# Retrieval scores, five tiles of the residual stream and two tiles' sums kept in SBUF; attention scores negated; gather rings of 8 and 8

## Chip, cores and metric

One core of a Trainium2 chip runs the whole kernel. Times are device microseconds of one execution; the number compared is the median of the runs.

## What is computed

One layer over 1024 tokens of width 1024, all float32. For a token block h:

```python
u = rmsnorm(h, mix_norm)
y = concat(window_attention(u), ssd_scan(u), chunk_attention(u))   # projections by w_in
h = h + y @ w_out
u = rmsnorm(h, ffn_norm)
q = (u @ w_query).reshape(seq, 8 heads, 2 halves, 128)
sc = einsum(q, sub_keys)                    # 128 keys for each half
top 16 of each half -> 16 x 16 sums -> best 16 pairs -> 128 experts of 16384 per token
h = h + sum_e gelu(u . expert_u[e]) * softmax(best)[e] * expert_v[e]
h = h + sigmoid(rmsnorm(h) @ w_gate) * (p @ w_proj)
```

The two attentions subtract the row's maximum (window attention: also over a learned sink) ahead of the exponential. The retrieval reads 128 rows of 4 KB from expert_u and 128 from expert_v for every token, picked by index: 2048 gathers of 128 rows (512 KB) each.

## The kernel before

The sequence is cut into eight tiles of 128 tokens, and these into four groups of two. The **front** of a group (`front_steps`, L201) is norm, projections, both attentions, the scan, output projection and second norm; the query projections and scores (`query_steps`, L193) follow it. The **retrieval** goes by slots: slot n (`slot_steps`, L234) gathers u row-block n (tile n//128, expert n%128) on POOL, takes its dot products on DVE (`dot`, L1703), and gathers the value block n - 44 (`BEHIND`). Four value blocks at a time (`Q`) are summed by PE (`values`, L2147) into two PSUM banks. After 128 slots the sum is added to the tile (`add_values`, L1721). The gate stage (`gate_steps`, L264) of a tile comes at slot 740 and later.

All engines run the same list, `whole_program` (L326): front of group 0 and two query units first (`before_slots`, L288), then the slots with the fronts of groups 1 to 3 spread over slots 11 to 726 (`FRONT_SPANS`, L278), by the costs of `PACE`. Each engine takes its own steps of it in that order and waits on semaphores alone.

**Rings.** u blocks land in `u_ring` of RU = 7 places, value blocks in `v_ring` of RV = 12. When the front's memory comes free (`front_gone`, L917), from slot 735 and value block 696, the rings grow by MORE_U = 6 and MORE_V = 4. POOL waits for u_free (one per dot) and v_free (one per four value blocks) before it gathers into a used place (L932, L946):

```python
elif RV <= n < GROW_V:
    pool.wait_ge(k.v_free, (n - RV) // Q + 1)
```

**Scores.** ACT copies the scores of a unit (two heads) from PSUM into `sc` (L1219); SP stores them to HBM (`keep_scores`, L792) and loads them by heads into `s_in` (`scores_in`, L798), two heads ahead. DVE's `top` (L1650) takes 16 of each half in place (L1644 to L1648), then 16 pairs, and the indices (L1684) on which the gathers wait. Heads k are worked in slots 16(k - 2) to 16(k - 1).

**Residual stream.** After the second norm SP stores both tiles of a group to HBM (L782) from `h`, and loads each into `tile_io` (L815) ahead of its own 128 slots. The tile with its values added is stored to `after` (L882) and loaded into `hg` for the gate stage (L832).

**Attention scores.** DVE adds the bias to the scores in PSUM and takes the maximum in one instruction (L1471 for the window, L1505 for the chunks), negates it in a second (L1476, L1509), and ACT takes exp(score - maximum) (L1071, L1087).

Of the kernel before, what the change touches and what calls it, by code (L numbers as in the profile page):

```python
# [12 lines left out]
P = 128  # L13
# [28 lines left out]
RU, RV, Q = 7, 12, 4  # L42
STEPS = P // Q

MORE_U, MORE_V = 6, 4
GROW_U, GROW_V = 735, 696
# [154 lines left out]
def front_steps(g):  # L201
# [18 lines left out]
    return out + [("n2_t", t, half) for t in tiles_of(g) for half in range(2)]  # L220
# [13 lines left out]
def slot_steps(n):  # L234
# [211 lines left out]
class Trunk:  # L446


    def __init__(self, nc, ctx, io):
# [48 lines left out]
        self.a_max = sb("a_max", [P, GT, A_HEADS])  # L498
# [3 lines left out]
        self.c_max = sb("c_max", [P, GT, C_HEADS])  # L502
# [22 lines left out]
        self.sc = in_yT(1024, 1024).rearrange("p (b n) -> p b n", n=UNIT)  # L525
# [42 lines left out]
        self.u_more = [cut(10240 + b * D, D) for b in range(4)] + [cut(19968 + (MORE_V + b) * D, D) for b in range(MORE_U - 4)]  # L568
# [8 lines left out]
        self.s_in = sb("s_in", [P, 2, 2 * PK])  # L577
# [3 lines left out]
        self.cand = sb("cand", [P, TOPK, TOPK])  # L581
# [4 lines left out]
        self.hot = sb("hot", [P, 2 * TOPK, TOPK])  # L586
        self.halves = sb("halves", [P, 2, TOPK])
# [15 lines left out]
        self.scores = dram("scores", (TILES * PH, P, 2 * PK))  # L603
# [9 lines left out]
        for g in range(GROUPS):  # L613
# [17 lines left out]
        self.sc_here = [sem(f"scores{b}_in") for b in range(2)]  # L631
        self.hg_in = [sem(f"hg{b}_in") for b in range(2)]
        self.h_in = [sem(f"h{b}_in") for b in range(2)]
        self.tile_here = [sem(f"tile{b}_in") for b in range(2)]
        self.h_out = [sem(f"h{b}_out") for b in range(2)]
        self.sc_out = [sem(f"scores{b}_out") for b in range(2)]
        (self.consts_in, self.row_in, self.consts_made, self.a_dist, self.ext_made,
         self.ext_out, self.skew_out, self.skew_cut, self.far_made, self.a_bias_full, self.sub_here, self.rows_ready,
         self.qk_ready, self.zeroed, self.steps_made, self.row_gain_in, self.act_link, self.dve_link, self.w_free, self.n1_root,
         self.n1_rs, self.xn_full, self.sq_sum, self.rooted, self.hn_full, self.a_neg_full, self.a_p_full, self.se_full, self.se_exp,  # L640
         self.pv_done, self.c_neg_full, self.c_p_full, self.yn_root, self.yn_rs, self.yn_full, self.bn_root, self.bn_rs, self.bn_full,
# [6 lines left out]
            "consts_in row_in consts_made a_dist ext_made "  # L648
            "ext_out skew_out skew_cut far_made a_bias_full sub_here rows_ready "
            "qk_ready zeroed steps_made row_gain_in act_link dve_link w_free n1_root "  # L650
            "n1_rs xn_full sq_sum rooted hn_full a_neg_full a_p_full se_full se_exp "
            "pv_done c_neg_full c_p_full yn_root yn_rs yn_full bn_root bn_rs bn_full "
# [15 lines left out]
    def u_slot(self, n):  # L668
# [6 lines left out]
        return self.u_ring[:, slot - MORE_U, :], self.u_in[slot - MORE_U], (GROW_U // RU + turn) * 16 + 16  # L675

# [34 lines left out]
def sync_program(nc, sp, k, io):  # L711
# [58 lines left out]
    def before_out(g):  # L770

        copied(("y_t", "b", g * GT + GT - 1, 1))
        for lt in range(GT):
            sp.dma_start(k.h[:, lt, :], rows(x, g * GT + lt)).then_inc(k.h_in[lt], 16)
# [14 lines left out]
    def score_no(t, u):  # L789
# [1571 lines left out]
```

## Time and profile before

| what | us |
|---|---|
| median of 3 runs | 3656.58 (3655.03 to 3668.95) |
| profiled execution | 3662.75 |
| its span, first to last instruction | 3661.0 |
| busy: PE, DVE, POOL, ACT | 2561.8, 2195.1, 1968.2, 823.1 |
| DMA | 1291.23 MB, mean 353 GB/s |

The span is that of the profiled execution. Shares of busy time are averages over stages that differ: read the stretches. A wait put down to "remote" is one for which no record of the releasing instruction fits.

### The profile page before, as it was taken

How to read it: one execution, taken by the hardware profiler on the slowest of the kernel's cores; microseconds unless marked ns; L12 is line 12 of the kernel's file. 1: busy time of each engine (PE TensorE's matmuls, PEld its weight loads, DVE VectorE, ACT ScalarE, POOL GpSimd, SP SyncE). 2: the span in 40 equal slices, each digit the busy share in tenths (PEclk: the TensorE clock that was granted, in tenths of full speed). 3: DMA queues.
4: the chain of work that ended last, by engine and by line, in shares of the span. 5: the costliest groups of instructions: out<-in, count | busy, mean ns of one | idle time of the engine just before them, and what ended most of it. 6: DMA issues, size and time to landing. Idle time of an engine off the chain costs nothing.

```text
span 3661.0 us, 34248 instructions
## 1 busy us (share of the span) xinstructions
PE 2561.8 (70%) x11010; PEld 1234.6 (34%) x11010; DVE 2195.1 (60%) x5390; ACT 823.1 (22%) x2006; POOL 1968.2 (54%) x2064
## 2 busy tenths in 40 slices
PE   8998767877878667657768768676773546554556
PEld 5754345433334444222233445232331111111111
DVE  1346756666556766486566566676655667665740
ACT  3432233222122222221122222231111111011110
POOL 0002544556555545556655555566656766666764
PEclk9899887778989777878889776778986777776777
DMA  4437998899999999989999898999999999999996
GB/s 176 149 132 291 380 345 322 298 363 366 420 418 420 363 340 323 358 317 398 420 418 420 335 361 317 343 362 384 420 398 418 413 373 383 397 379 382 391 364 253
DMA packets 352232, 1291.23 MB, mean 353 GB/s; under 512 B 39048, under 2 KB 61744, under 8 KB 333368
## 3 DMA queue, kind: packets, MB, share of 16 engines
q0 software_dynamic: 294912, 1073.87, 75.5%
q1 hardware_dynamic: 57144, 215.17, 15.2%
q8 instruction: 91, 1.49, 0.1%
q14 instruction: 85, 0.70, 0.0%
HBM read 1268.28 MB, written 24.15 MB: 353 GB/s over the span
## 4 chain that ended last, share of the span: by engine, by line
PE 28%; DVE 21%; issue 14%; another core or an unknown queue 14%; DMA 10%; POOL 8%; ACT 5%; SPq 0%; POOLq 0%; DVEq 0%; ACTq 0%
DVE u_ring L1709 8%; DMA u_ring<-peer_u,idx_u 6%; PE ps L2165 5%; PE ps L1894 5%; PE ps L2098 5%; POOL v_ring L950 4%; POOL u_ring L936 3%; DMA v_ring<-peer_v,idx_v 3%; PE ps L2013 2%; PE ps L2087 2%; DVE front L1709 2%; PE ps L1981 2%; PE ps L2005 1%; PE ps L1991 1%
## 5 line engine op out<-in xcount | busy, mean ns | idle before, releaser
L936 POOL DMA_INDIRECT u_ring<-peer_u,idx_u x889 | 852.6, 959 | 1107.5 <-DVE dots L1709 539.0
L1709 DVE CUSTOM_DVE_ANT_0 u_ring<-u_ring,ps 128x1024 f32<-128x1024 f32 x889 | 1061.8, 1217 | 271.3 <-DMA u_ring<-peer_u,idx_u 161.3
L950 POOL DMA_INDIRECT v_ring<-peer_v,idx_v x940 | 902.8, 960 | 438.3 <-issue 266.6
L2165 PE MATMUL ps<-v_ring,spread 128*32 128x512 f32 x3760 | 710.1, 794 | 432.8 <-DMA v_ring<-peer_v,idx_v 249.8
L1894 PE MATMUL ps<-front 128*128 128x512 f32 x1024 | 465.2, 608 | 21.7 <-issue 20.4
L2165 PEld LDWEIGHTS ps<-v_ring,spread 128*32 128x32 f32 x3760 | 144.4, 132 | 827.7 <-issue 821.5
L1894 PEld LDWEIGHTS ps<-front 128*128 128x128 f32 x1024 | 194.9, 194 | 284.1 <-issue 283.6
L2098 PE MATMUL ps<-front 128*128 128x512 f32 x512 | 235.7, 608 | 29.5 <-issue 28.0
L2013 PE MATMUL ps<-front 128*128 128x256 f32 x768 | 194.9, 410 | 6.2 <-issue 5.8
L1709 DVE CUSTOM_DVE_ANT_0 front<-front,ps 128x1024 f32<-128x1024 f32 x135 | 160.7, 1218 | 55.6 <-DMA front<-peer_u,idx_u 41.5
L2013 PEld LDWEIGHTS ps<-front 128*128 128x128 f32 x768 | 155.1, 207 | 48.5 <-issue 26.1
L2196 PE MATMUL ps<-front 128*128 128x512 f32 x256 | 134.1, 680 | 44.1 <-issue 33.7
L936 POOL DMA_INDIRECT front<-peer_u,idx_u x135 | 129.5, 959 | 53.6 <-issue 39.3
L2098 PEld LDWEIGHTS ps<-front 128*128 128x128 f32 x512 | 96.8, 193 | 165.8 <-issue 164.5
L2165 PE MATMUL ps<-front,spread 128*32 128x512 f32 x336 | 83.9, 841 | 93.1 <-DMA front<-peer_v,idx_v 52.4
L2087 PE MATMUL ps<-front 128*128 128x512 f32 x256 | 124.1, 643 | 32.0 <-issue 32.0
L1505 DVE CUSTOM_DVE_ANT_0 front<-ps,front 128x640 f32<-128x640 f32 (+2 forms) x64 | 42.1, 658 | 131.7 <-PE ps L1981 86.7
L950 POOL DMA_INDIRECT front<-peer_v,idx_v x84 | 78.9, 940 | 56.7 <-remote 33.8
L1247 ACT ACTIVATE front<-ps,consts 128x128 f32<-128x128 f32 x200 | 55.3, 383 | 215.1 <-remote 182.1
L1991 PE MATMUL ps<-ident,front 128*128 128x128 f32 x240 | 53.1, 359 | 70.6 <-ACT front L1087 63.8
L1981 PE MATMUL ps<-front 64*128 64x128 f32 x480 | 88.0, 341 | 13.1 <-ACT front L1075 5.0
L2196 PEld LDWEIGHTS ps<-front 128*128 128x128 f32 x256 | 54.3, 218 | 127.0 <-issue 118.0
(259 smaller groups left out, 3114.3 us busy)
## 6 DMA issues: line engine op xcount, KB each, us to landing
front<-weight_blocks SPq DMA_DIRECT2D x140, 1024.0 KB
v_ring<-peer_v,idx_v POOLq DMA_INDIRECT x940
u_ring<-peer_u,idx_u POOLq DMA_INDIRECT x889
front<-x SPq DMA_DIRECT2D x16, 512.0 KB
scores<-front SPq DMA_DIRECT2D x32, 256.0 KB
s_in<-scores SPq DMA_DIRECT2D x64, 128.0 KB
front<-c_bias_all SPq DMA_DIRECT2D x32, 192.0 KB
front<-keys_turned SPq DMA_DIRECT2D x4, 1024.0 KB
```

Of the source, the lines that this page charges most:

```text
L936: nc.gpsimd.indirect_dma_start(row, None, io["peer_u"][0], bass.IndirectOffsetOnAxis(ap=k.idx_u[:, t % 2, j:j + 1], axis=0)).then_inc(here ...
L950: nc.gpsimd.indirect_dma_start(row, None, io["peer_v"][0], bass.IndirectOffsetOnAxis(ap=k.idx_v[:, m % 2, column:column + 1], axis=0)).the ...
L1247: act_fn(dst[:, c, :], ps[:, c * P:(c + 1) * P], ACT.Copy, scale=gains[:, c:c + 1]).then_inc(copied_, 1)
L1709: nc.vector.tensor_tensor_reduce(out=row, in0=row, in1=k.un_ps, scale=1.0, scalar=0.0, op0=ALU.mult, op1=ALU.add, accum_out=k.dots[:, t % ...
L1894: last = mm(ps, k.uT[:, half * WCH + c, cols(t)], w[:, c, :], start=(half == 0 and c == 0), stop=(half == 1 and c == WCH - 1))
L1981: last = mm(ps[:, n * P:(n + 1) * P], k.qT_c[side, i // 2, cols(t)], k.kT_c[side, i // 2, kt % 6, :], start=True, stop=True)
L1991: last = turn(ps[:, j * P:(j + 1) * P], k.c_logits[:, (first + n) % 2, at:at + P], ident)
L2013: last = mm(ps[:, 0:NG], w[:, j, c % 2 * P:(c % 2 + 1) * P], k.uT[:, j, :], start=(j == 0), stop=(j == DCH - 1))
L2087: last = mm(ps, k.uT[:, c, cols(t)], w[c // WCH][:, c % WCH, :], start=(c == 0), stop=(c == DCH - 1))
L2098: last = mm(ps, k.yT[:, k.o_chunks[part] + j, cols(t)], w[:, j, :], start=(part == 0 and j == 0), stop=(part == 3 and j == WCH - 1))
L2165: last = mm(k.acc_ps[32 * j:32 * j + 32, half * 512:(half + 1) * 512], centres[:, at:at + 32], row[:, half * 512:(half + 1) * 512], start= ...
L2196: last = mm(ps[:, half * 512:(half + 1) * 512], k.fT[:, c, :], k.wg[:, c, half * 512:(half + 1) * 512], start=(c == 0), stop=(c == DCH - 1))
```

## The change

- The scores stay in SBUF: `scores` holds two tiles' scores (8 heads x 256), ACT writes them there and `top` reads and overwrites them in place. ACT's copy for tile t waits until DVE has taken the same heads of tile t - 2. The HBM buffer, `sc`, `s_in`, the SP steps `q_s` and `s_in` go.
- Tiles 0 and 1 keep their stream in `tile_io`; tiles 2, 4 and 6 are copied by ACT from `h` to `tile_io` in a new step `hold`, at the end of the group's front. Tiles 3, 5 and 7 go through HBM as before.
- The sums of tiles 5 and 6 are written to `kept`, in the front's memory, and the gate stage works on them there.
- Queries and the sink are scaled by -1, the biases change sign, DVE takes the minimum in place of the maximum, ACT uses scale -1; the negating instructions L1476 and L1509 go.
- `cand` shares memory with `hot`. The rings become 8 and 8, growing by 4 and 4 at slot 736 and value block 696.
- At the start, head 0's selection stands ahead of the second query unit, and `un` of tile 0 behind it.

```diff
-RU, RV, Q = 7, 12, 4
+RU, RV, Q = 8, 8, 4
-MORE_U, MORE_V = 6, 4
-GROW_U, GROW_V = 735, 696
+MORE_U, MORE_V = 4, 4
+KEPT = 2
+GROW_U, GROW_V = 736, 696
...
-    return out + [("n2_t", t, half) for t in tiles_of(g) for half in range(2)]
+    return out + [("n2_t", t, half) for t in tiles_of(g) for half in range(2)] + [("hold", g * GT)] * (g > 0)
+
+def through_hbm(t):
+    return t >= GT and t % GT > 0
...
-    if k + 1 < TILES * PH and s == 8:
-        out.append(("s_in", k + 1))
-    if t < LAST and h == 6 and s == 8:
+    if t < LAST and h == 6 and s == 8 and through_hbm(t + 1):
         out.append(("un_in", t + 1))
...
 def before_slots():
-    out = front_steps(0) + query_steps(0, [0]) + [("un_in", 0), ("s_in", 0), ("s_in", 1), ("un", 0)] + query_steps(0, [1])
-    for k in range(2):
-        out += [("top", k, i) for i in range(6)] + [("g_exp", k), ("g_norm", k)]
-    return out + [("s_in", 2)]
+    tops = [[("top", k, i) for i in range(6)] + [("g_exp", k)] for k in range(2)]
+    return (front_steps(0) + query_steps(0, [0]) + [] + tops[0] + query_steps(0, [1])
+            + [("un", 0)] + tops[1] + [("g_norm", 0), ("g_norm", 1)])
...
-        self.sc = in_yT(1024, 1024).rearrange("p (b n) -> p b n", n=UNIT)
-        self.u_more = [cut(10240 + b * D, D) for b in range(4)] + [cut(19968 + (MORE_V + b) * D, D) for b in range(MORE_U - 4)]
+        self.u_more = [cut(10240 + b * D, D) for b in range(MORE_U)]
+        self.kept = [cut(19968 + (MORE_V + b) * D, D) for b in range(KEPT)]
-        self.s_in = sb("s_in", [P, 2, 2 * PK])
+        self.scores = sb("scores", [P, 2, PH, 2 * PK])
-        self.cand = sb("cand", [P, TOPK, TOPK])
         self.hot = sb("hot", [P, 2 * TOPK, TOPK])
+        self.cand = self.hot[:, 0:TOPK, :]
...
+    def h_of(self, t):
+        return self.tile_io[:, t, :] if t < GT else self.h[:, t % GT, :]
+    def sum_of(self, t):
+        return self.kept[t - LAST + KEPT] if LAST - KEPT <= t < LAST else self.hg[:, t % 2, :]
...
     def keep_tiles(g):
-        for t in tiles_of(g):
+        for t in filter(through_hbm, tiles_of(g)):
             sp.wait_ge(k.un_full, t + 1)
-            sp.dma_start(rows(k.stream, t), k.h[:, t % GT, :]).then_inc(k.h_out[t % GT], 16)
+            sp.dma_start(rows(k.stream, t), k.h_of(t)).then_inc(k.h_out, 16)
...
-        elif kind == "add" and at[0] < LAST:
+        elif kind == "add" and at[0] < LAST - KEPT:
             sp.wait_ge(k.sum_full, at[0] + 1)
             sp.dma_start(rows(k.after, at[0]), k.tile_io[:, at[0] % 2, :]).then_inc(k.after_out, 16)
...
     def front_gone():
+        pool.wait_ge(k.tile_held, GROUPS - 1)
+        pool.wait_ge(k.h_out, 16 * (GROUPS - 1))
         for lt in range(GT):
             b = k.bank["q_s", LAST - GT + 1 + lt, QUERY_UNITS - 1]
             pool.wait_ge(k.copied[b.place], b.done)
-            pool.wait_ge(k.h_out[lt], 16 * GROUPS)
-            pool.wait_ge(k.sc_out[lt], 16 * GROUPS * QUERY_UNITS)
...
+    def hold(t):
+        copied(("o", t // GT, 1, 0))
+        act.wait_ge(k.after_out, 16 * (t - 1))
+        act_fn(k.tile_io[:, t % 2, :], k.h_of(t), ACT.Copy).then_inc(k.tile_held, 1)
...
     def q_s(t, u):
         _, ps, copied_ = filled(("q_s", t, u))
-        o = t // GT * QUERY_UNITS + u
-        if o:
-            act.wait_ge(k.sc_out[t % GT], o * 16)
-        act_fn(k.sc[:, t % GT, :], ps, ACT.Copy).then_inc(copied_, 1)
+        if t >= 2:
+            act.wait_ge(k.scores_taken, (t - 2) * PH + 2 * u + 2)
+        act_fn(k.scores[:, t % 2, 2 * u:2 * u + 2, :], ps.rearrange("p (h n) -> p h n", h=2), ACT.Copy).then_inc(copied_, 1)
...
         nc.vector.tensor_tensor_reduce(
-            out=k.c_logits[:, o % 2, 0:n], in0=ps[:, 0:n], in1=k.c_bias[:, i % 2, C_KEYS - n:], scale=1.0, scalar=NEG,
-            op0=ALU.add, op1=ALU.max, accum_out=k.c_max[:, lt, i:i + 1]).then_inc(copied_, 1)
-        dve.wait_ge(copied_, b.done)
-        ts(k.c_neg[:, lt, i:i + 1], k.c_max[:, lt, i:i + 1], -1.0, None, ALU.mult).then_inc(k.c_neg_full, 1)
+            out=k.c_logits[:, o % 2, 0:n], in0=ps[:, 0:n], in1=k.c_bias[:, i % 2, C_KEYS - n:], scale=1.0, scalar=-NEG,
+            op0=ALU.add, op1=ALU.min, accum_out=k.c_neg[:, lt, i:i + 1]).then_inc(copied_, 1)
...
     def add_values(t):
         dve.wait_ge(k.v_free, (t + 1) * STEPS)
         dve.wait_ge(k.un_kept, t + 1)
+        if t == LAST - KEPT:
+            dve.wait_ge(k.tile_held, GROUPS - 1)
...
         if t < LAST:
-            tt(k.tile_io[:, t % 2, :], k.acc_ps, k.tile_io[:, t % 2, :], ALU.add).then_inc(k.sum_full, 1)
+            place = k.sum_of(t) if t >= LAST - KEPT else k.tile_io[:, t % 2, :]
+            tt(place, k.acc_ps, k.tile_io[:, t % 2, :], ALU.add).then_inc(k.sum_full, 1)
```

## Rows read from the trace of the kernel before

**Rows 1.** The page's head and its part 1: busy us (share of span) x instructions.
```profile
span 3661.0 us, 34248 instructions
PE 2561.8 (70%) x11010; PEld 1234.6 (34%) x11010; DVE 2195.1 (60%) x5390; ACT 823.1 (22%) x2006; POOL 1968.2 (54%) x2064
```

**Rows 2.** Stretch, length, busy (x count) of PE, PEld, DVE, ACT, POOL; PEclk, DMA, GB/s.
```profile
361.00:900.00 539.00, 392.20 (x1805) 221.23 (x1806) 363.80 (x915) 153.36 (x393) 292.93 (x305) 0.79 0.91 344
900.00:1200.00 300.00, 246.10 (x1024) 112.84 (x1022) 182.43 (x446) 75.07 (x168) 169.77 (x178) 0.92 1.02 419
...
2800.00:3560.00 760.00, 428.37 (x1570) 125.95 (x1572) 486.54 (x1142) 105.35 (x249) 511.19 (x532) 0.71 0.99 387
```

**Rows 3.** Timeline of PE and of POOL: start, us, engine, line, [idle before <- releaser].
```profile
2917.74 3.63 PE L2165 MATMUL ps<-v_ring,spread 128*32 128x512 f32 x16 [6.04 <-DMA v_ring<-peer_v,idx_v]
...
2948.88 0.94 POOL L950 DMA_INDIRECT v_ring<-peer_v,idx_v  x1 [6.27 <-remote]
...
3047.86 0.94 POOL L936 DMA_INDIRECT front<-peer_u,idx_u  x1 [0.30 <-issue]
```

**Rows 4.** Waits, total us, times, longest: 361 to 2720, 2500 to 2800, 2800 to 3560.
```profile
POOL u_ring L936 <- DVE dots L1709: 518.4, 190, 12.9
...
POOL v_ring L950 <- remote: 65.8, 28, 4.6
POOL v_ring L950 <- PE ps L2165: 26.7, 12, 10.3
...
POOL front L936 <- DMA scores<-front: 12.8, 1, 12.8
...
POOL v_ring L950 <- remote: 56.1, 15, 6.3
...
POOL front L950 <- remote: 33.8, 9, 5.5
...
POOL v_ring L950 <- PE ps L2165: 6.9, 2, 6.6
```

**Rows 5.** Timeline of the start, 300 to 320 us.
```profile
301.06 0.60 ACT L1219 ACTIVATE front<-ps 128x512 f32<-128x512 f32 x1 [0.40 <-PE ps L2124]
...
309.12 0.29 DVE L1644 MAX8 top<-s_in 128x8 f32<-128x128 f32 x1
...
319.46 1.09 POOL L936 DMA_INDIRECT u_ring<-peer_u,idx_u  x1 [314.01 <-DVE idx_u L1684]
```

**Rows 6.** DMA issues in 900 to 1200 us: count, KB each.
```profile
scores<-front SPq DMA_DIRECT2D x8, 256.0 KB
...
stream<-front SPq DMA_DIRECT2D x2, 512.0 KB
...
s_in<-scores SPq DMA_DIRECT2D x6, 128.0 KB
tile_io<-stream SPq DMA_DIRECT2D x1, 512.0 KB
```

**Rows 7.** Timeline of one chunk attention item; waits of ACT over the span.
```profile
1363.52 0.15 DVE L1509 TENSOR_SCALAR c_neg<-c_max 128x1 f32<-128x1 f32 x1
...
1363.70 0.83 ACT L1087 ACTIVATE front<-front,c_neg 128x640 f32<-128x640 f32 x1 [2.12 <-DVE c_neg L1509]
...
ACT front L1087 <- DVE c_neg L1509: 129.8, 44, 7.6
...
ACT front L1071 <- DVE a_neg L1476: 93.0, 25, 9.2
```

**Rows 8.** Timeline of SP and ACT from 2600 to 2622 us.
```profile
2602.43 0.33 SPq L882 DMA_DIRECT2D after<-tile_io  x1
...
2620.53 0.60 ACT L1208 ACTIVATE front<-ps 128x512 f32<-128x512 f32 x1 [2.32 <-PE ps L2109]
```

**Rows 9.** Timeline of the tail: the last gather and PE's last step on it.
```profile
3624.51 0.94 POOL L950 DMA_INDIRECT v_ring<-peer_v,idx_v  x1 [0.30 <-issue]
...
3630.86 3.35 PE L2165 MATMUL ps<-v_ring,spread 128*32 128x512 f32 x16 [3.07 <-DMA v_ring<-peer_v,idx_v]
```

More of the change, by code:

```diff
@@ L810, in stream_in @@
     def stream_in(t):
[L812 to L813 removed]
+        sp.wait_ge(k.h_out, 16 * (t // GT))
+        if t < LAST:
             sp.wait_ge(k.after_out, 16 * (t - 1))
[L815 removed]
+        else:
+            sp.wait_ge(k.sum_full, t - 1)
+        sp.dma_start(k.tile_io[:, t % 2, :], rows(k.stream, t)).then_inc(k.tile_here, 16)
     def gate_weights():
@@ L837, in store @@
             sp.wait_ge(k.g_done, t + 1)
-            sp.dma_start(rows(k.out, t), k.hg[:, t % 2, :]).then_inc(k.stored, 16)
+            sp.dma_start(rows(k.out, t), k.sum_of(t)).then_inc(k.stored, 16)
             return
@@ L980, in n1 @@
     def n1(g):
-        if g:
-            for lt in range(GT):
-                act.wait_ge(k.h_out[lt], 16 * g)
-        else:
+        if g >= 2:
+            act.wait_ge(k.tile_held, g - 1)
+            act.wait_ge(k.h_out, 16 * (g - 1))
+        if g == 0:
             chain.link(act_fn(k.ms[:, 0:1], k.eps[:], ACT.Sqrt, bias=k.eps[:, 0:1], scale=1.0))
@@ L1079, in a_o @@
         part = k.a_sink[:, t % GT, :]
-        act_fn(part, part, ACT.Exp).then_inc(k.se_exp, 1)
+        act_fn(part, part, ACT.Exp, scale=-1.0).then_inc(k.se_exp, 1)
     def c_s(g, half, n):
@@ L1084, in c_s @@
         o, lt = (g * 2 + half) * 8 + n, t % GT
-        act.wait_ge(k.c_neg_full, o + 1)
+        copied(("c_s", g, half, n))
         part = k.c_logits[:, o % 2, 0:len(c_keys(t)) * P]
-        act_fn(part, part, ACT.Exp, bias=k.c_neg[:, lt, i:i + 1], accum_out=k.c_sum[:, lt, i:i + 1]).then_inc(k.c_p_full, 1)
+        act_fn(part, part, ACT.Exp, bias=k.c_neg[:, lt, i:i + 1], scale=-1.0, accum_out=k.c_sum[:, lt, i:i + 1]).then_inc(k.c_p_full, 1)
     def x_copy(g, c):
@@ L1281, in g_root @@
             copied(("g_mm", t - 1))
-        chain.link(act_fn(k.g_square, k.hg[:, t % 2, :], ACT.Square, accum_out=k.g_ms[:, 0:1]))
+        chain.link(act_fn(k.g_square, k.sum_of(t), ACT.Square, accum_out=k.g_ms[:, 0:1]))
         root(k.g_ms[:, 0:1], D).then_inc(k.g_root, 1)
@@ L1350, in scalar_program @@
             n2_t(*at)
+        elif kind == "hold":
+            hold(*at)
         elif kind == "q_t":
@@ L1647, in sixteen_best @@
         chain.link(nc.vector.max(vals[:, 8:16], scratch))
-        chain.link(nc.vector.max_index(idx[:, 8:16], vals[:, 8:16], scratch))
+        return nc.vector.max_index(idx[:, 8:16], vals[:, 8:16], scratch)
     def top(kk, step):
         if step < 2:
+            t, head = divmod(kk, PH)
             if step == 0:
-                dve.wait_ge(k.sc_here[kk % 2], (kk // 2 + 1) * 16)
-            part = k.s_in[:, kk % 2, step * PK:(step + 1) * PK]
-            sixteen_best(k.top[:, step, :], k.top_i[:, step, :], part, part)
+                copied(("q_s", t, head // 2))
+            part = k.scores[:, t % 2, head, step * PK:(step + 1) * PK]
+            last = sixteen_best(k.top[:, step, :], k.top_i[:, step, :], part, part)
+            if step:
+                last.then_inc(k.scores_taken, 1)
+            else:
+                chain.link(last)
         elif step == 2:
+            dve.wait_ge(k.scores_taken, kk + 1)
             chain.link(nc.vector.tensor_copy(k.top_f[:], k.top_i[:]))
-            chain.link(tt(k.cand[:], k.top[:, 0, :].unsqueeze(2).broadcast_to([P, TOPK, TOPK]),
+            chain.link(tt(k.cand, k.top[:, 0, :].unsqueeze(2).broadcast_to([P, TOPK, TOPK]),
                           k.top[:, 1:2, :].broadcast_to([P, TOPK, TOPK]), ALU.add))
@@ L1723, in add_values @@
         dve.wait_ge(k.un_kept, t + 1)
+        if t == LAST - KEPT:
+            dve.wait_ge(k.tile_held, GROUPS - 1)
+            dve.wait_ge(k.h_out, 16 * (GROUPS - 1))
+            for lt in range(GT):
+                filled(("q_s", LAST - GT + 1 + lt, QUERY_UNITS - 1))
         if t < LAST:
-            tt(k.tile_io[:, t % 2, :], k.acc_ps, k.tile_io[:, t % 2, :], ALU.add).then_inc(k.sum_full, 1)
+            place = k.sum_of(t) if t >= LAST - KEPT else k.tile_io[:, t % 2, :]
+            tt(place, k.acc_ps, k.tile_io[:, t % 2, :], ALU.add).then_inc(k.sum_full, 1)
             return
@@ L2183, in g_t @@
             at = (half * 4 + c) * P
-            last = turn(ps[:, c * P:(c + 1) * P], k.hg[:, t % 2, at:at + P], ident)
+            last = turn(ps[:, c * P:(c + 1) * P], k.sum_of(t)[:, at:at + P], ident)
         last.then_inc(filled, 1)
```

105 lines of the change are left out of this document (42 added, 63 removed).

## The prediction, made before the changed kernel was run

> **What bounds the kernel now.** First the page's head [rows 1]: a span of 3661.0 us, in which no engine is busy all the time. The profiled execution took 3662.75 us; the median of the runs is 3656.58, so I take 6.2 us off any sum made against this execution. Then the busy time by stretches [rows 2]. The retrieval gathers begin at some 320 us and the rest of the program beside them falls into three kinds of stretch. In 900 to 1200 us (and alike in 1700 to 2000 and 2500 to 2800) the DMA engines are busy all the time and move 419 GB/s: there the transfers are the bound, weight blocks and gathers together. In 361 to 900 and 1200 to 1700 (attention and scan of a group) they move some 344 GB/s: a chain over PE, DVE and ACT paces the slots. In 2800 to 3560 it is 387 GB/s, and POOL is the one to look at: 532 gathers, each 0.94 us and a gap of 0.30 us behind it [rows 3], make 532 x 1.245 = 662 us, and the waits of its own in that stretch [rows 4] are 56.1 + 33.8 + 6.9 = 96.8 us. That is 759 of the 760 us. So in the last third POOL's issue plus its waits ahead of the value rows (L950) is the whole time.
>
> What are these waits? The reader should look at [rows 3]. PE's step that reads a set of value rows has its last matmuls recorded up to 2917.74 + 3.63 = 2921.37, yet POOL, which stands before the gather that needs this step's rows back (counted from the start of the program it is value row 764, whose place held row 748), goes on only at 2948.88. Its wait is put down to nobody's record. I read it as a v_free signal that comes up to 27.5 us after the matmuls. Whatever makes it late, the ring's depth is what covers it.
>
> **The change, part by part.** All sums are in us, minus is a gain.
>
> *Start.* ACT has tile 0's first scores at 301.06 + 0.60 = 301.66, but DVE takes the first top-16 only at 309.12, after the scores and the tile have gone through HBM and back [rows 5]. With the scores in SBUF, and un(0) moved behind head 0, DVE begins at 301.7. The first gather, now at 319.46 [rows 5], comes 7.5 earlier, and with it every slot: -7.5.
>
> *Bytes.* Gone are 32 stores of 256 KB and 64 loads of 128 KB of scores (16.8 MB), five stores and five loads of the stream and two of each for the sums (14 x 0.524 = 7.3 MB): 24.1 MB. At the 419 GB/s of a dense stretch [rows 2] that is 57.5 us, which bounds their worth from above. What they are worth depends on where they lie. In the dense stretch shown there are 8 score stores, 6 score loads, one of the two stream stores and the tile load that go [rows 6]: 2.10 + 0.79 + 0.52 + 0.52 = 3.93 MB. The other two dense stretches list the same counts. 3 x 3.93 = 11.8 MB at 419 GB/s is 28.2. In the attention stretches and the last third the DMA isn't at its level of 419, so I cost the other 12.3 MB at nothing there; if that were wrong they'd be worth up to 29 more. Taken: -28.2. SP's queue loses these issues too; it waits for the rest as before.
>
> *Start of the large rings.* POOL waits 12.8 once for the last score store before it may use the front's memory [rows 4]. Now it waits for ACT's copy, which is some 10 us earlier. Between 0 and -12.8, as DMA is busy there; the middle: -6.
>
> *Negated scores.* c_neg (L1509) starts at 1363.52 and the exponential at 1363.70 [rows 7]: 0.18 per item goes; a pair of window A is alike. ACT waited for these 44 and 25 times, so at most 69 x 0.19 = -13; PE's queue is beside it with other work, I take half: -7. Minimum for maximum in the same DVE instruction, and the signs, cost nothing: the same instructions run.
>
> *hold.* Three ACT copies of 1024 columns; a copy of half that takes 0.60 [rows 5]: up to +3.6, on an engine that is busy a fifth of the time: 0. They wait for the store of tile t-2's sum. The tightest is the last: that store is issued at 2602.43, the copy would stand behind the turned tile's copies at 2620.5 [rows 8], 18 us later, so it hides; if the cover went, gelu, spreading and idx_v copies queue behind it on ACT and PE's value steps behind those. The new wait of q_s is for the top-16 of two tiles back; its tightest place is tile 7's last unit, one slot behind the head that frees it: up to one slot, 3 us, taken 0.
>
> *Rings.* The u ring goes from 7 to 8 places (13 to 12 at the end), the v ring from 12 to 8 (16 to 12 at the end). Value rows are given back by fours. POOL issues u row n and then v row n-44, so with R places it may be at slot n when PE's step of slot n-R+3 has signalled: PE may lie 9 slots behind now and 5 then; at the end 13 and 9. From a signal to the next signal that depends on it: three more slots of POOL, 3 x 2.49 = 7.5, then from the issue of a gather to its matmuls 3630.86 - 3624.51 = 6.35, then 3.35 of matmuls [rows 9]: 17.2. Between these stand, at 8 places, two steps; a slot takes 300/89 = 3.37 in the dense stretch (178 gathers [rows 2], two a slot), so 2 x 4 x 3.37 = 27, and the ring is deep enough on average and short when PE or the signal is 10 late. At the end a slot is 760/266 = 2.86: 16 places give four steps, 45.7, and 17.2 + 27.5 = 44.7 just fits: this is why today's waits are short. 12 places give 34.3, and such a late signal costs 10.4.
>
> Price at the end: today 15 + 9 + 2 = 26 waits. Each can grow by the four places' gathers, 8 x 1.245 = 10.0: up to 260. Below it is 0, and a gain is excluded as the v ring only gets shorter and POOL has next to no other wait there that could shrink. Between, I take a quarter, +65: POOL delayed by one wait meets the next late signal later as well, so only what exceeds the rows' slack is paid again. Price in 361 to 2720: today 28 + 12 = 40 waits, 92.5 in all, so 0 to 400; but POOL waits 518.4 for dots there [rows 4], spare time in which a later v gather disappears. Near the low end: +25. The longer u ring can only turn some of those waits into earlier data that nobody is short of: 0. Tail after the last dot: POOL reaches the ring's end four gathers earlier, 0 to +5: +4.
>
> On the 6.35 us: the Trainium skill ("DMA: Bandwidth & Descriptors", section "Anatomy of one DMA — SWDGE (gpsimd) path") puts one such DMA at 2.0 us plus bytes over 436e3, an estimate of 3.2 us for 512 KB. The row is twice that, with the gather queue loaded, and the measurement decides; by the page's figure the loop is 14 us, the ring terms would shrink to some +60, and the sum to about +10.
>
> **Sum:** -7.5 - 28.2 - 6 - 7 + 65 + 25 + 4 = +45.3. 3662.75 + 45.3 = 3708.0 for a profiled execution, 3702 against the median. A measurement of this kernel can tell about 0.5%, 18 us, from no change.
>
> **The rivals.**
> (a) The rings are deep enough: late signals are absorbed by slack, and only the gains stay, 3656.6 - 48.7 = 3608, faster. Decides: POOL's waits ahead of v gathers stay near 97 and 92 us in the two stretches. For it: POOL's 518 us of spare in the first two thirds, and that a POOL which is slowed may see fewer late signals. Against: the last third is filled by POOL to within 1 us. Chance 0.28.
> (b) Both sides cancel: ring terms of 30 to 67 give 3638 to 3675, middle 3656. Chance 0.15.
> (c) The ring shortage also breaks the dense stretches: PE holds two steps' rows only, DMA idles while a weight step runs. 80 there, 130 at the end, 5 in the tail: 3656.6 - 48.7 + 215 = 3823. Decides: GB/s in 900 to 1200 under 400 and PE's waits for v rows doubled. Chance 0.12.
> (d) The scores don't bind where I think, since the gather queue leaves room (the bytes are worth 0 in the dense stretches too): +28 on any case; it is inside the range.
>
> **How the numbers follow.** My forecast 3702 has 0.45. Faster is (a), 0.28; same is (b), 0.15; slower is mine and (c), 0.57. Low end: (a) with a little of the 29 for the other bytes, 3597. High end: between mine and (c), half the growth of every wait at the end (130) and 50 before, 3657 - 49 + 185 = 3793; above it most of (c) is left out. The forecast's own range is 3676 to 3760.
>
> **What would show it.** First gather near 312 us and no score transfers; dense stretches still near 419 GB/s with more gathers per 100 us; c_neg gone and the exponential 0.1 us behind the DVE read; POOL's waits at L950 up from 92 to over 150 us before 2700 us and from 97 to some 160 in the last third, where it makes under 70 gathers per 100 us. Wrong if those waits haven't grown, or if PE waits for v rows much longer while POOL does not: then the landing, not the signal, is the bound.

## The result, and the profile after

The changed kernel takes 3516.08 us (median of 9 runs, 3503.38 to 3533.43) against 3659.76 (10 runs of the kernel before, 3655.03 to 3668.95): a ratio of 0.9606, interval 0.9587 to 0.9626, 144 us faster. The forecast was 3702, slower, and its range of 3597 to 3793 doesn't hold the result. The profiled execution took 3518.15.

Page head and part 1 of the changed kernel; compare [rows 1].

```profile
span 3516.4 us, 33937 instructions
PE 2480.0 (71%) x11010; PEld 1203.5 (34%) x11010; DVE 2186.2 (62%) x5295; ACT 823.4 (23%) x2009; POOL 1961.0 (56%) x2064
```

PE is busy 82 us less for the same 11010 matmuls; its mean granted clock over the span is 0.81 of full speed in place of 0.80. The other engines are busy within 9 us as long as before. As no engine is busy throughout, it is mostly waits that went. The stretches show where (columns as in [rows 2]).

```profile
361.00:900.00 539.00, 408.94 (x1889) 223.26 (x1890) 371.75 (x915) 146.69 (x376) 298.72 (x310) 0.84 0.92 358
900.00:1200.00 300.00, 240.58 (x1088) 116.51 (x1086) 193.75 (x476) 84.06 (x205) 183.80 (x192) 0.90 1.02 418
2660.00:3420.00 760.00, 402.59 (x1560) 118.10 (x1556) 481.93 (x1127) 105.95 (x248) 505.21 (x534) 0.70 0.98 381
```

The dense stretch moves 418 GB/s as before, now with 192 gathers in place of 178. The attention stretch gained 14 GB/s, and its granted clock (PEclk) rose from 0.79 to 0.84. The last third, shifted by 140 us, does 534 gathers in 760 us, where it did 532: there nothing was lost. The start of the dot product of the same slot in both traces gives the same picture: slot 0 is 13.3 us earlier, slot 128 41.6, slot 384 82.1, slot 640 142.3, and the last, slot 1023, 145.5. Nearly all of the gain lies ahead of slot 650, and the 65 us that I had expected to lose behind it aren't there.

POOL's waits in 361 to 2640 us of the changed kernel (total us, times, longest):

```profile
POOL v_ring L935 <- PE ps L2172: 330.5, 80, 13.2
...
POOL v_ring L935 <- remote: 135.2, 64, 3.8
POOL u_ring L921 <- DVE dots L1710: 57.9, 77, 6.3
```

The value ring did turn into POOL's wait: 466 us, far beyond the 92 us of before [rows 4]. But the waits for dots went from 518 to 58 at the same time, and the sum of the two fell from 611 (up to 2720 us) to 524. In 2660 to 3420 us the waits ahead of value gathers are about as before, 102.6 in place of 96.8:

```profile
POOL v_ring L935 <- remote: 67.9, 22, 5.5
...
POOL front L935 <- remote: 19.4, 5, 6.0
POOL v_ring L935 <- PE ps L2172: 9.8, 5, 4.1
POOL front L935 <- PE ps L2172: 5.5, 2, 4.6
```

The start (timeline, compare [rows 5]): DVE takes the first top-16 as soon as ACT has copied the scores, and the first gather comes at 306.91 in place of 319.46.

```profile
295.93 0.60 ACT L1209 ACTIVATE scores<-ps 128x512 f32<-128x512 f32 x1 [0.40 <-PE ps L2131]
296.56 0.30 DVE L1636 MAX8 top<-scores 128x8 f32<-128x128 f32 x1 [20.78 <-ACT scores L1209]
...
306.91 1.93 POOL L921 DMA_INDIRECT u_ring<-peer_u,idx_u  x1 [301.47 <-DVE idx_u L1682]
```

### The profile page after: what moved, and what is told of

The parts are those of the page before. It is cut to its first block, busy times and chain, and to the rows that moved or that the text cites. A ratio compares the mean times of both kernels' runs of the same rounds, so it can differ in the third digit from the quotient of the medians.

```text
span 3516.4 us, 33937 instructions
## 1 busy us (share of the span) xinstructions
PE 2480.0 (71%) x11010; PEld 1203.5 (34%) x11010; DVE 2186.2 (62%) x5295; ACT 823.4 (23%) x2009; POOL 1961.0 (56%) x2064
## 4 chain that ended last, share of the span: by engine, by line
PE 27%; POOL 18%; DMA 14%; issue 14%; DVE 13%; another core or an unknown queue 12%; ACT 3%; POOLq 0%; DVEq 0%; ACTq 0%
POOL v_ring L935 8%; POOL u_ring L921 7%; DMA v_ring<-peer_v,idx_v 7%; DVE u_ring L1710 6%; PE ps L2172 6%; DMA u_ring<-peer_u,idx_u 6%; PE ps L1901 5%; PE ps L2105 3%; PE ps L2020 3%; PE ps L2094 3%; POOL front L935 2%; POOL front L921 1%; PE ps L1988 1%; PE ps L2205 1%
## 5 line engine op out<-in xcount | busy, mean ns | idle before, releaser
L1710 DVE CUSTOM_DVE_ANT_0 u_ring<-u_ring,ps 128x1024 f32<-128x1024 f32 x928 | 1114.0, 1217 | 445.9 <-DMA u_ring<-peer_u,idx_u 352.6
L935 POOL DMA_INDIRECT v_ring<-peer_v,idx_v x912 | 868.9, 953 | 794.2 <-PE ps L2172 344.0
L921 POOL DMA_INDIRECT u_ring<-peer_u,idx_u x928 | 890.0, 959 | 635.1 <-DVE idx_u L1682 301.5
L2172 PE MATMUL ps<-v_ring,spread 128*32 128x512 f32 x3648 | 638.0, 801 | 552.5 <-DMA v_ring<-peer_v,idx_v 412.7
L2172 PEld LDWEIGHTS ps<-v_ring,spread 128*32 128x32 f32 x3648 | 129.9, 132 | 890.5 <-issue 888.7
L2172 PE MATMUL ps<-front,spread 128*32 128x512 f32 x448 | 105.5, 892 | 127.7 <-DMA front<-peer_v,idx_v 78.4
L1710 DVE CUSTOM_DVE_ANT_0 front<-front,ps 128x1024 f32<-128x1024 f32 x96 | 115.7, 1218 | 57.1 <-DMA front<-peer_u,idx_u 40.2
L2105 PEld LDWEIGHTS ps<-front 128*128 128x128 f32 x512 | 96.8, 193 | 135.5 <-issue 135.4
L935 POOL DMA_INDIRECT front<-peer_v,idx_v x112 | 107.4, 958 | 60.4 <-issue 31.7
L921 POOL DMA_INDIRECT front<-peer_u,idx_u x96 | 90.5, 942 | 29.3 <-issue 26.2
L1988 PEld LDWEIGHTS ps<-front 64*128 64x128 f32 x480 | 79.9, 250 | 47.7 <-issue 36.2
```

Of the source, the lines that this page charges most:

```text
L921: nc.gpsimd.indirect_dma_start(row, None, io["peer_u"][0], bass.IndirectOffsetOnAxis(ap=k.idx_u[:, t % 2, j:j + 1], axis=0)).then_inc(here ...
L935: nc.gpsimd.indirect_dma_start(row, None, io["peer_v"][0], bass.IndirectOffsetOnAxis(ap=k.idx_v[:, m % 2, column:column + 1], axis=0)).the ...
L1710: nc.vector.tensor_tensor_reduce(out=row, in0=row, in1=k.un_ps, scale=1.0, scalar=0.0, op0=ALU.mult, op1=ALU.add, accum_out=k.dots[:, t % ...
L1988: last = mm(ps[:, n * P:(n + 1) * P], k.qT_c[side, i // 2, cols(t)], k.kT_c[side, i // 2, kt % 6, :], start=True, stop=True)
L2105: last = mm(ps, k.yT[:, k.o_chunks[part] + j, cols(t)], w[:, j, :], start=(part == 0 and j == 0), stop=(part == 3 and j == WCH - 1))
L2172: last = mm(k.acc_ps[32 * j:32 * j + 32, half * 512:(half + 1) * 512], centres[:, at:at + 32], row[:, half * 512:(half + 1) * 512], start= ...
```

## What the trace of before held that I had passed over

I had seen one signal of PE come 27.5 us late in the last third, and treated it as a matter of that third [rows 3]. The attention stretches have them too, and there they stop everybody. Timeline of the kernel before, all engines, 2339 to 2368 us:

```profile
2339.42 7.88 PE L2087 MATMUL ps<-front 128*128 128x512 f32 x16
...
2351.85 0.59 PE L2165 MATMUL ps<-v_ring,spread 128*32 128x512 f32 x1 [1.51 <-issue]
...
2357.50 0.94 POOL L950 DMA_INDIRECT v_ring<-peer_v,idx_v  x1 [0.30 <-issue]
...
2363.18 0.60 ACT L1130 ACTIVATE front<-ps 128x512 f32<-128x512 f32 x1 [23.21 <-remote]
...
2365.52 0.16 DVE L1689 RECIPROCAL gsum<-gsum 128x1 f32<-128x1 f32 x1 [17.34 <-ACT gexp L1225]
...
2368.06 7.19 PE L2087 MATMUL ps<-front 128*128 128x512 f32 x12 [15.63 <-issue]
```

PE's matmuls of L2087 are recorded up to 2347.30, and the increment they make for ACT is recorded at 2363.16. ACT waits for it (put down to "remote", since no record fits), DVE waits for ACT, POOL then for DVE's dots, and PE starts its next block at 2368. What comes before is an unbroken run of gathers on POOL, one each 1.245 us, the last at 2357.50. DVE has no instruction from 2348.18 on, PE none between 2352.44 and 2368.06, and from 2358.44, when that gather's issue ends, to 2363.16 no compute engine has one.

To see whether this is a rule I took, for each recorded increment of a semaphore, the last instruction that makes this increment and ended before it; the time between is how late the signal is. It is a lower bound, as an earlier instruction may have made the increment, provided that no record of an instruction is missing: every run here has the same 11010 matmuls on record. Kernel before, 361 to 2600 us:

```
signals of   gathers issued in the 12 us before   signals   over 5 us late   mean us
ACT          any                                   695        0              0.01
DVE          any                                  1608        0              0.01 to 0.26
PE           0 to 5                                153        2              0.03 to 0.25
PE           6 to 7                                331       64              2.55
PE           8                                     140       24              2.48
PE           9 to 11                                46       21              4.58
```

Only PE's signals are over 5 us late, and nearly all of them when POOL issues gathers close together. (DVE's have a trace of it: 24 of its 1608 are over 1 us late, the latest 4.5 us.) So the theory that the runs had to test: **late signals (L)**. A POOL that runs free issues its gathers in runs, PE's signals come late behind them, and front chain and dots wait for these. A value ring of 8 ties POOL to PE's progress and so breaks the runs. Its rivals were **the u ring's eighth place (R)**, and **the removed bytes (B)**.

## The experiments

Each ratio is to the kernel before, timed beside it on the same chip (median 3662 to 3681 us), with its 95% interval. "Late" counts PE's signals over 5 us late, up to the 1356th gather (about slot 700) and, behind the slash, in the last third, of some 600 to 680 and some 100 to 115; the kernel before has 111 / 58, the changed one 71 / 49. Each count is of one profiled execution. Three variants of the changed kernel that leave its pace alone (7 u places, bytes put back, one more instruction) have 82, 77 and 80 in the first part, so a difference of ten says little.

**Rings alone**, on the kernel before:

```diff
-RU, RV, Q = 7, 12, 4
-MORE_U, MORE_V = 6, 4
-GROW_U, GROW_V = 735, 696
+RU, RV, Q = 8, 8, 4
+MORE_U, MORE_V = 4, 4
+GROW_U, GROW_V = 736, 696
```

> The kernel before with the rings of the change alone: u 8 and v 8, growing by 4 and 4 at slot 736 and value block 696. Theory R (the eighth u place pays: POOL's 518 us of waits for dots go, and the value ring hardly matters): 3560 to 3590, and those waits fall below 100 us. Theory B (the removed bytes pay): within 15 us of 3657, or slower. My prediction's ring terms: slower by some 94, 3750.

3580.82 us, 0.9727 (0.9697 to 0.9757): 100 us faster; late 65 / 55. Most of the gain comes from the rings, with the opposite sign to my term. This run alone can't tell which ring: its time is also what theory R says, and POOL's waits for dots in 361 to 2640 us fell from 517.8 to 44.8.

**Changed kernel with 7 u places:** `RU, RV = 7, 8`, `GROW_U = 735`.

> The changed kernel with 7 u places in place of 8 (11 at the end), growing at slot 735. Theory R: most of the gain goes, 3580 to 3640, with the waits for dots back at over 300 us. Theory B: 3516 to 3535, as the bytes stay away.

3538.88, 0.961 (0.9583 to 0.9636), the ratio of the changed kernel, with 76.8 us of waits for dots in the same window, not over 300: R falls. The eighth u place is worth nothing here, which leaves the shorter value ring.

**Bytes put back.** At the SP steps of the stores and loads that went:

```diff
+        elif kind == "q_s":
+            copied(("q_s", *at))
+            h0 = at[0] * PH + 2 * at[1]
+            extra(k.fake_s[h0:h0 + 2].rearrange("h p n -> p h n"), rows(x, at[0])[:, 0:4 * PK].rearrange("p (h n) -> p h n", h=2))
+        elif kind == "s_in":
+            if at[0] >= 2:
+                sp.wait_ge(k.idx_full, at[0] - 1)
+            extra(k.fake_l[at[0]], rows(x, at[0] // PH)[:, 0:2 * PK])
```

and 14 copies of 512 KB at the places of the stream's and the sums' transfers.

> The changed kernel with the 24.1 MB put back as copies from HBM to HBM that nobody reads, issued by SP at the places of the stores and loads that went. Theory B: 3600 to 3657, all or most of the gain gone. Theory R: at most the 28 us of my byte term, 3516 to 3545.

3583.0, 0.974 (0.9708 to 0.9772); late 77 / 44. Against the changed kernel's 0.9606 that is 0.0134 x 3660 = 49 us, 35 to 63 when both intervals are taken in: more than my 28, less than B needs. By slots the lag behind the changed kernel is 13 us at slot 128, 31 at 576 and 65 at the end, so it grows outside the dense stretches as well. The run is not the exact reverse of the change: its copies go from HBM to HBM, where the transfers that went had one end in SBUF, so the 49 is an approximate price.

**One more instruction for each attention item**, where the negation stood:

```diff
+        dve.wait_ge(copied_, b.done)
+        ts(k.c_neg[:, lt, i:i + 1], k.c_max[:, lt, i:i + 1], 1.0, None, ALU.mult).then_inc(k.c_neg_full, 1)
```

(for the chunks; a pair of the window alike)

> The changed kernel with one more DVE instruction for each attention item between the minimum and the exponential (a copy by 1.0 where the negation stood). My term: +7. Theory N (the negation was on the path of every item and its loss compounds): +30 or more, 3546. Theories R and B: within 10 us of 3516.

3551.21, 0.9652 (0.9626 to 0.9679): 17 us, 5 to 29 with both intervals; late 80. My 7 lies inside; whether it is 7 or 17 stays open.

**Waits of a ring of 8 in a ring of 12**, kernel before:

```diff
         elif RV <= n < GROW_V:
-            pool.wait_ge(k.v_free, (n - RV) // Q + 1)
+            pool.wait_ge(k.v_free, (n - 8) // Q + 1)
```

> The kernel before, rings of 7 and 12 places kept, but POOL waits ahead of a value gather (up to block 696) as if the ring had 8 places. Theory T (what pays in the change of rings is only that POOL runs at most five slots ahead of PE, so that its gathers come in no long runs and PE's signals come less late): about 0.973 of before, as with the rings of the change alone, and fewer PE signals over 5 us late. Theory M (the memory, its places or the eighth u place pays): within 0.5% of before.

3577.26, 0.9741 (0.9705 to 0.9777), late 78 / 57. One number in one wait, and nothing else of memory or work, gives 95 us. The ring pays by making POOL wait.

**A brake from DVE**, kernel before: the u wait as of 5 places.

```diff
-            pool.wait_ge(k.u_free, n - RU + 1)
+            pool.wait_ge(k.u_free, n - 5 + 1)
```

> The kernel before, but POOL waits ahead of a u gather (up to row 735) as if that ring had 5 places; the value ring is as before. If any brake on POOL's lead pays: 0.97 to 0.985. If the brake has to come from PE (its progress, not DVE's): no gain, or slower, as u rows then come late.

3726.84, 1.0141 (1.0113 to 1.017), late 113 / 60. POOL waits more for dots,

```profile
POOL u_ring L936 <- DVE dots L1709: 597.9, 196, 14.1
```

(517.8 in the kernel before in the same window, 361 to 2640 us), but after each wait it catches up in a run, and the late signals stay. Not any brake will do.

**A rest on POOL that waits for nobody**, kernel before:

```diff
+        if n % Q == 0 and n < GROW_V:
+            for _ in range(6):
+                rest.link(nc.gpsimd.memset(k.rest[:], 0.0))
         row, here, _ = k.v_slot(n)
```

> The kernel before with a rest of some 2.4 us on POOL (six fills of 256 columns that nobody reads) ahead of every fourth value gather up to block 696: it waits for nobody. If runs of gathers without a break make PE's signals late: faster than before, 0.975 to 0.99, and fewer PE signals over 5 us late. If only the tie to PE's progress pays: 1.00 to 1.02.

3585.26, 0.9754 (0.9729 to 0.9778), late 25 / 63, none over 8 us in the first part (69 before). A POOL that does nothing for a while makes the kernel 90 us faster, with the old rings and all the old bytes. It needs no tie to PE. L stands.

The traces also show the runs of gathers that L speaks of. Of some 1330 gathers between 361 us and the 1356th, so many stand in unbroken runs of ten or more, each 1.245 us behind the last:

```
kernel                          gathers in runs of 10 or more   late signals
before                          461                             111
before, DVE's brake             402                             113
before, rings of 8 and 8        198                              65
before, waits of a ring of 8    175                              78
changed                         251                              71
before, rest on POOL             11                              25
```

**The brake in the last third too**, changed kernel: `(n - RV - MORE_V) // Q + 1` becomes `(n - 8) // Q + 1`.

> The changed kernel, but in the last third too POOL waits ahead of a value gather as if the ring had 8 places of its 12. If the brake pays wherever it stands: 3500 or less, up to 40 us faster than the changed kernel (ratio to before under 0.955). If POOL is the bound there, as my prediction has it: 20 to 80 us slower, 0.966 to 0.98.

3566.34, 0.9716 (0.9678 to 0.9754), late 80 / 35: fewer late signals there, yet 1.1%, 40 us, slower than the changed kernel. With 12 places at the end nothing was lost, with 8 it is: the price that I had feared is there, one step of the ring further. Its size is rough: in the profiled executions this kernel lies 10 us behind the changed one at slot 704 already, where their waits hardly differ yet, and 30 us at slot 1023.

**The rest in the changed kernel**, in one piece (eight fills of 128 columns ahead of every fourth value gather):

> The changed kernel with a rest on POOL ahead of every fourth value gather up to block 696 (eight fills of 128 columns, some 2.3 us). If the value ring of 8 places and the rest cure the same thing, late PE signals: within 1% of the changed kernel, ratio to before 0.952 to 0.966. If late signals that the ring of 8 leaves (71 over 5 us) still cost, and the rest takes them away as it did in the kernel before (25 were left): 0.945 to 0.955. If the rest costs POOL time that it no longer has: above 0.966.

3578.85, 0.9753 (0.9723 to 0.9782), late 20 / 55: the third case, 54 us slower than without. Fewer late signals are not all: DVE's waits for u rows are 318.4 us up to slot 704 where the changed kernel has 237.6, and PE's for value rows 338.8 where it has 216.7.

**The rest spread out.** Kernel before, one or two fills ahead of each value gather:

```diff
+        if n < GROW_V:
+            for _ in range(1 + n % 2):
+                rest.link(nc.gpsimd.memset(k.rest[:], 0.0))
```

> The kernel before with the same fills as in the rest of 2.4 us, but spread: one or two of 256 columns ahead of each value gather, so that no break is longer than 0.8 us. If the mean rate of gathers counts: 0.975 as with the rest in one piece. If it takes a break of some microseconds for the signals to catch up: 0.985 to 1.00, with 60 or more PE signals over 5 us late.

3506.98, 0.9561 (0.9532 to 0.959), and 0 / 55 late. Timeline of POOL in it:

```profile
1401.69 0.94 POOL L938 DMA_INDIRECT u_ring<-peer_u,idx_u  x1 [0.30 <-issue]
1402.63 0.33 POOL L955 MEMSET rest<- 128x256 f32 x1
1403.23 0.94 POOL L957 DMA_INDIRECT v_ring<-peer_v,idx_v  x1 [0.27 <-issue]
1404.48 0.93 POOL L938 DMA_INDIRECT u_ring<-peer_u,idx_u  x1 [0.30 <-issue]
1405.40 0.70 POOL L955 MEMSET rest<- 128x256 f32 x2
1406.38 0.94 POOL L957 DMA_INDIRECT v_ring<-peer_v,idx_v  x1 [0.27 <-POOL rest L955]
1407.62 0.94 POOL L938 DMA_INDIRECT u_ring<-peer_u,idx_u  x1 [0.30 <-issue]
```

A pair of gathers now takes 2.79 and, with two fills, 3.14 us (from 1404.48 to 1407.62) by turns, a mean of 2.97, where a run of before does it in 2.49. Neither of my two guesses held: this is better than the rest in one piece, and no break of microseconds is needed. What is to be avoided is the fast pair. How many gathers went out in the 12 us before does not decide by itself: of 453 signals behind 8 of these spaced gathers none is over 5 us late, where it was 24 of 140. ACT's waits for PE that are put down to "remote" show it; kernel before, 361 to 2650 us:

```profile
ACT front L1075 <- remote: 127.8, 16, 24.3
...
ACT front L1012 <- remote: 85.5, 7, 16.6
...
ACT front L1033 <- remote: 84.7, 5, 23.1
...
ACT front L1098 <- remote: 73.5, 7, 18.2
```

and with the spread fills, up to the same slot, all that is left at the steps of the front:

```profile
ACT front L1082 <- remote: 1.2, 1, 1.2
...
ACT front L1181 <- remote: 0.7, 1, 0.7
```

(L1082 is the line that was L1075.)

What fills the time instead is the DMA. Windows of the kernel before and of this one (columns as in [rows 2]):

```profile
361.00:2500.00 2139.00, 1541.24 (x7154) 812.05 (x7154) 1394.60 (x3452) 536.38 (x1333) 1207.11 (x1259) 0.81 0.94 365
361.00:2500.00 2139.00, 1603.33 (x7604) 832.22 (x7605) 1503.02 (x3657) 559.27 (x1390) 1619.36 (x2358) 0.84 1.00 396
```

The DMA engines' share goes from 0.94 to 1.00 and the rate from 365 to 396 GB/s. The granted clock rises too, from 0.81 to 0.84; how much of the 161 us comes by way of the clock was not separated.

**The same in the changed kernel**, two fills of 128 columns ahead of each value gather (2.94 us a pair):

> The changed kernel with the fills spread, two of 128 columns ahead of each value gather (0.6 us). If the rate of gathers counts and not the length of a break: as the changed kernel with the rest in one piece, 0.945 to 0.966. If a long break is needed: at or above the changed kernel's 0.961.

3491.01, 0.9513 (0.9484 to 0.9541), late 0 / 53. The spread fills do not cost what the rest in one piece did.

**Half the bytes in the last third**, kernel before:

```diff
-        nc.gpsimd.indirect_dma_start(row, None, io["peer_v"][0],
+        nc.gpsimd.indirect_dma_start(row if n < GROW_V else row[:, 0:UNIT], None, io["peer_v"][0] if n < GROW_V else io["peer_v"][0].rearrange("r (h d) -> (r h) d", h=2),
```

(the u gathers alike, from row 735). The kernel leaves out half of each row, and an index i picks the i-th piece of 2 KB, which is not the row that it named before; only its time and its waits can be read.

> The kernel before, but the gathers of the last third (u from row 735, values from block 696) bring only 2 KB of each 4 KB row; the other half of a place keeps what was there, and the dot products and sums run over it. The number of gathers and their rows stays, the bytes are halved. If the bytes in flight make PE's signals late: under 20 signals over 5 us late in the last third in place of 58, and 60 to 100 us faster, as POOL's 97 us of waits go. If the issue of gathers does it: 45 or more late signals, waits of 60 us or more on POOL ahead of value gathers, and at most 40 us faster.

3666.58, 0.9998 (0.9976 to 1.0021), late 114 / 56. Windows of this kernel, and POOL's waits there, 2800 to 3560 us:

```profile
2800.00:3560.00 760.00, 430.03 (x1544) 124.48 (x1544) 487.62 (x1149) 106.54 (x253) 512.73 (x531) 0.70 0.67 199
```

```profile
POOL v_ring L950 <- remote: 44.2, 11, 6.1
POOL front L950 <- remote: 34.5, 8, 6.5
...
POOL v_ring L950 <- PE ps L2165: 11.4, 3, 6.1
```

The DMA share falls from 0.99 to 0.67 and the rate from 387 to 199 GB/s, yet there are 531 gathers in 760 us, 90 us of waits and as many late signals. Neither the last third nor the late signals go by bytes at these rates; they go by the number of gathers and their pace.

**Where the fills end.** Four more kernels.

> The changed kernel with the spread fills, and in the last third too one fill of 128 columns ahead of each value gather. If late PE signals cost POOL its waits there (61 + 20 + 15 us in 2800 to 3560) and a fill takes them away for some 0.2 us each (328 x 0.2 = 66): ratio to before 0.94 to 0.951, no PE signal over 5 us late. If POOL's issue is all that counts there: 0.955 to 0.97.

Changed kernel, spread fills, and one of 128 columns to the end: 3496.84, 0.9544 (0.9506 to 0.9582), late 0 / 41. A pair takes 2.68 us in the last third (3100.22 to 3102.90): late signals are fewer and still there, and nothing is won.

> The kernel before with one fill of 8 columns (some 0.1 us) ahead of each value gather up to block 696, so that the rate of gathers hardly changes. If it takes a lower rate or idle time: 0.985 to 1.00, and 60 or more PE signals over 5 us late. If any instruction between two gathers lets PE's signals through: 0.95 to 0.965 and none late.

Kernel before, one fill of 8 columns: 3640.52, 0.9933 (0.9909 to 0.9958), late 101 / 58. An instruction between gathers isn't enough.

> The changed kernel with one fill of 8 columns ahead of each value gather, to the end. If any instruction between gathers will do: the fastest so far, 0.93 to 0.945. If it takes a lower rate: 0.955 to 0.965.

Changed kernel, fills of 8 columns to the end: 3514.43, 0.9591 (0.9552 to 0.963), late 65 / 50. A pair takes 2.58 us. So it is the rate: where POOL runs free at 2.49 or 2.58 us a pair there are late signals, at 2.68 (in the last third) somewhat fewer, and at 2.94, or at 2.79 and 3.14 by turns, none over 5 us. A steady 2.79 was not tried.

> The kernel before with rings of 8 and 8 and the spread fills up to block 696. If shorter value rings paid only by making PE's signals less late: 0.955 to 0.96, as with the old rings and fills (0.956), or slower by what the missing places cost, up to 0.98. If the rings have a gain of their own: 0.93 to 0.945.

Kernel before, rings of 8 and 8, spread fills: 3544.48, 0.9664 (0.9623 to 0.9704), late 0 / 53. This is the run that weighs my ring term. With no signal late in the first two thirds, the ring of 8 costs 0.9664 - 0.9561 = 1.0%, 38 us (19 to 56 with both intervals). POOL's waits for PE are back, which the old rings with fills don't have (1.2 us, once):

```profile
POOL rest L955 <- PE ps L2172: 100.2, 37, 9.7
```

**Places moved from the u ring to the value ring**, changed kernel with spread fills: 7 and 9 (`GROW_U, GROW_V = 735, 693`), and 6 and 10 (732, 700).

> The changed kernel with the spread fills (two of 128 columns ahead of each value gather up to block 693) and rings of 7 and 9 in place of 8 and 8. With fills, the rings of 8 and 8 cost 0.9664 - 0.9561 = 1.0% against 7 and 12. If the missing value places cost it, one of the four back is worth up to 10 us: 0.948 to 0.951. If the u ring's eighth place has a worth with fills: 0.953 or more.

> As before, with rings of 6 and 10 (growing at slot 732 and block 700). If the value places are what is short: 0.944 to 0.950. If six u places are too few (a cap of five cost 1.4% in the kernel before): 0.955 or more.

7 and 9: 3466.67, 0.9462 (0.9445 to 0.9479), late 1 in the first part (5.2 us), the fastest of all, 53 us under the changed kernel by the ratios (0.0144 x 3660). Against rings of 8 and 8 with the same fills it is 19 us, more than the 10 at most that I expected of one place. 6 and 10: 3479.37, 0.9507 (0.9488 to 0.9526), late 0 there. POOL's waits in 361 to 2440 us of the kernel with 7 and 9 show both rings at work and neither short:

```profile
POOL u_ring L923 <- DVE dots L1717: 64.8, 79, 6.6
POOL rest L940 <- PE ps L2179: 53.4, 24, 4.6
```

With 6 and 10 it is 121.0 for dots and 9.9 for PE.

## Why the prediction was wrong

By ratios, times 3660 us, the change is a chain of four parts (another order of the steps could share it out otherwise):

```
before -> spread fills (no late signals)          1      -> 0.9561   -161
       -> rings of 8 and 8                        0.9561 -> 0.9664    +38
       -> bytes, start, negation and the rest     0.9664 -> 0.9513    -55
       -> fills away (late signals back, 71)      0.9513 -> 0.9606    +34
```

- **The step that failed** is the price of the rings, +65 at the end and +25 before, and in it the lower bound: "Below it is 0, and a gain is excluded as the v ring only gets shorter". A shorter ring makes POOL wait, and I took a wait of POOL to be able only to delay. In place of +94 with the tail's 4, the rings alone gave -100. The hole was an earlier sentence: "Whatever makes it late, the ring's depth is what covers it". I didn't ask what makes it late, and it was the run-ahead that the depth allows. Rival (a) named the mechanism in half a sentence ("a POOL which is slowed may see fewer late signals") and gave it no price.
- **The sign to look for** was wrong with it. "POOL's waits at L950 up from 92 to over 150 us before 2700 us" came true with 466, and the kernel was 144 us faster: these waits came in place of those for dots, and they broke up the runs. How long POOL waits doesn't measure what is lost. In the last third, where some 160 was expected, it was 102.6.
- **The rings' cost as such** was not invented. With no late signals it is 38 us in the first two thirds, where I had +25. In the last third I had +65, and it is about 0 with 12 places (from slot 768 to 1023 the lead even stays, 149.6 to 145.5 us), but 40 us with 8.
- **Bytes**: -28, measured some -49 (35 to 63). The transfers outside the dense stretches were costed at nothing, where the upper bound of 29 more is nearer to what was measured.
- **Start**: -7.5, measured -12.6 at the first gather. 5.1 us of it come from the front of group 0, which delivers the scores at 295.93 and not 301.06.
- **Negation**: -7, measured -17 with an interval of 5 to 29. ACT's exponentials still wait for DVE, now for the read of the minimum (over the span 95.3 and 47.0 us, where it was 129.8 and 93.0 [rows 7]):

```profile
ACT front L1072 <- DVE c_neg L1499: 95.3, 35, 6.6
...
ACT front L1056 <- DVE a_neg L1467: 47.0, 18, 7.5
```

- **The gains together**: -48.7 with the front's memory is near the -55 of the chain (37 to 73 with both intervals), but not for the right reasons. Measured one by one in the changed kernel, with its late signals, bytes, start and negation come to 49 + 12.6 + 17 = 79. The -55 is taken with the signals on time, where the DMA engines are busy all the time: 24.1 MB at 396 GB/s would be 61 us by itself, an estimate. How the parts overlap was not tried, nor were the copies of `hold`, the kept sums and the order of the front's memory by themselves.
- **The last third** was read right in one point, that POOL's issue fills it (half the bytes change nothing), and wrong in the other, that four places less would be paid for.
- **From issue to matmuls.** With half the bytes the last gather takes 3632.13 to 3635.90, 3.77 us, against 6.35 [rows 9]. So 256 KB less are 2.6 us less. The Trainium skill ("DMA: Bandwidth & Descriptors", section "Anatomy of one DMA — SWDGE (gpsimd) path") has the same form, a fixed part and one by bytes, but its rate would make it 0.6 us (an estimate from its figure); here the measurement decides, and one pair of gathers is all that shows it. It changes nothing of the sum.

What stays open: by what way fast gathers hold up PE's signals, DVE's by 4.5 us at most, and ACT's not at all. One hint is that late ones can come together: in the stretch shown, the increments of L2087 and of the value step behind it, whose matmuls end 5.1 us apart on record (2347.30 and 2352.44), come at 2363.16 and 2363.31. The ends of matmuls are modelled, so it may be the last matmuls themselves that are late, and not their increments; these traces don't tell the two apart.

## What to carry to other kernels

Before a queue's depth is costed, look at what the producer does with the depth: a deeper ring lets it run in bursts, and a burst can have a price of its own that no busy share shows. Waits put down to nobody ("remote") that grow with another engine's run-ahead are a cause to be found, not a background; a few idle instructions on the producer, enough of them to slow it, test it in one run. And try the pacing and the depth apart: here even spacing of the gathers, with the ring deep, gives all that the short ring gave and 60 us more.

## What the runs showed of the hardware

- PE's increments come late behind fast runs of GpSimd gathers (128 rows each): in the kernel before, where a pair takes 2.49 us in a run, 111 of 677 signals are over 5 us late, the latest 21.4 us; with pairs of 2.79 and 3.14 us by turns none of some 609. In 361 to 2600 us of the kernel before ACT and DVE have none over 5 us late.
- It goes by the number of gathers, not the bytes: 58 of 103 with 512 KB each, 56 of 110 with 256 KB, at 387 and 199 GB/s.
- The pace at which they stop lies between 2.68 and 2.94 us a pair: 65 late signals in the first part at 2.58, none there at 2.94, and 41 in the last third at 2.68.
- The same number of idle fills on POOL gave 0.9754 in one piece and 0.9561 spread.
- A gather of 128 rows takes 1.245 us of POOL whatever its bytes: 532 of them in 760 us with 512 KB each, 531 with 256 KB.
